# A hybrid decoder layer: constants first, the SWA mask on GpSimd, later FF weight copies, and seven projections of the second group ahead of the scores

### What is the reference?

```python
a = rms_norm(h, g_attn_pre[i])
z = a @ w_in[i]
fq, fk, fv, ff, sq, sk, sv = jnp.split(z, splits, axis=-1)
log_f = jax.nn.log_sigmoid(ff + b_forget[i])
# FoX: 8 heads of 64, causal softmax, logit[t,s] += sum_{s<j<=t} log f_j
fox = forgetting_attention(fq, fk, fv, log_f)
# SWA: 8 query heads, 2 key heads, per block of 128 queries and 256 keys:
#   s = q k / 8 + bias[bucket(dist)];  s = where(0 <= dist < 128, s, -inf)
#   m = max(s, sink);  e = exp(s - m);  denom = sum(e) + exp(sink - m)
swa = sliding_window_attention(sq, sk, sv, swa_sinks[i], rel_bias)
h = h + rms_norm(concatenate([fox, swa]) @ w_out[i], g_attn_post[i])
m = rms_norm(h, g_ff_pre[i])
h = h + rms_norm(square(relu(m @ w_ff1[i])) @ w_ff2[i], g_ff_post[i])
h = h + rms_norm((p[i] @ w_ple[i]) * sigmoid(h @ w_ple_gate[i]), g_ple_post[i])
```

### What was edited?

The small constants (gT, sinks, forget bias, the constant matrices) go from SyncE's queue, behind the loads of x, to ScalarE's queue as its first instructions; the exponential of the sinks follows at once. The bias load comes after the second load of x, the mask load is gone, and the gain row GB is loaded during the slots of group 0. GpSimd writes BM from the bias with two affine selects ahead of its slot loop, and only then issues the FF weight copies, one at every seventh slot from slot 4. VectorE no longer adds bias and mask. In `pre`, ST of group 1 stands after the first eight jobs, and VA x4, VB x2 and KS of group 1 among the projections of group 0. The squares of group 1 on ScalarE stand together in the step ahead of ST.

```diff
@@ -37,8 +37,10 @@
         self.jobs = []
         self.step = []
         pre = [("ST", 0, 0)] + [("VA", 0, i) for i in range(4)] + [("VB", 0, 0), ("VB", 0, 1), ("KS", 0, 0)]
-        pre += [("QS", 0, i) for i in range(4)] + [("FG", 0, 0), ("KF", 0, 0), ("KF", 0, 1), ("FR", 0, 0)]
-        pre += [("KF", 0, 2), ("KF", 0, 3), ("QF", 0, 0), ("ST", 1, 0)] + [("QF", 0, i) for i in range(1, 4)]
+
+        pre += [("ST", 1, 0)] + [("QS", 0, i) for i in range(4)] + [("VA", 1, i) for i in range(4)]
+        pre += [("VB", 1, 0), ("VB", 1, 1), ("FG", 0, 0), ("KS", 1, 0)] + [("KF", 0, i) for i in range(4)]
+        pre += [("FR", 0, 0)] + [("QF", 0, i) for i in range(4)]
         self.npre = len(pre)
         at = {}
         for i, j in enumerate(pre):
@@ -47,6 +49,7 @@
             f = [("VA", T + 1, i) for i in range(4)] + [("VB", T + 1, 0), ("VB", T + 1, 1), ("KS", T + 1, 0)]
             f += [("KF", T + 1, i) for i in range(4)] + [("FG", T + 1, 0), ("QF", T + 1, 0), ("QF", T + 1, 1)]
             f += [("FR", T + 1, 0), ("QF", T + 1, 2), ("QF", T + 1, 3)]
+            f = [j for j in f if j not in pre]
             if T < 2:
                 f += [("ST", T + 2, 0)]
             f += [("QS", T + 1, i) for i in range(4)]
@@ -374,13 +377,6 @@
             def _(sp):
                 for k in range(4):
                     sp.dma_start(out=XS[:, 2 * k:2 * k + 2, :], in_=xs[0, :, 2 * k:2 * k + 2, :]).then_inc(d_x[k], 16)
-                sp.dma_start(out=vw(MH, 63616, 384, F32), in_=cstD[:, :]).then_inc(d_c[0], 16)
-                sp.dma_start(out=G, in_=gT[:, :]).then_inc(d_c[1], 16)
-                sp.dma_start(out=BFt, in_=bfg[:, :]).then_inc(d_c[2], 16)
-                sp.dma_start(out=SK, in_=sinks[:, :]).then_inc(d_c[3], 16)
-                sp.dma_start(out=BSTG[:, 0:2048], in_=biasT[:, :]).then_inc(d_c[4], 16)
-                sp.dma_start(out=BSTG[:, 2048:4096], in_=maskS[:, :]).then_inc(d_c[5], 16)
-                sp.dma_start(out=GB, in_=gR[0:1, :].broadcast_to([128, 1024])).then_inc(d_gb, 16)
 
                 def xload(T):
 
@@ -401,6 +397,7 @@
                                  in_=rD[T, 2 * p:2 * p + 2, :].partition_broadcast(128)).then_inc(d_cb[u % 2], 16)
 
                 xload(1)
+                sp.dma_start(out=BSTG, in_=biasT[:, :]).then_inc(d_c[4], 16)
                 rstore(0)
                 xload(2)
                 cload(0, 0)
@@ -414,6 +411,8 @@
                             sp.dma_start(out=H[:, t, :], in_=xh[128 * t:128 * t + 128, :]).then_inc(d_h[t // 4], 16)
                     cload(T, 2)
                     cload(T, 3)
+                    if T == 0:
+                        sp.dma_start(out=GB, in_=gR[0:1, :].broadcast_to([128, 1024])).then_inc(d_gb, 16)
                     if T < 3:
                         rstore(T + 1)
                         cload(T + 1, 0)
@@ -495,8 +494,14 @@
                     pl.tensor_tensor(H[:, t, :], H[:, t, :], src, ALU.add).then_inc(s_hu, 1)
 
 
+                neg = pl.to_reg(NEG)
+                pl.wait_ge(d_c[4], 16)
+                for t in range(2):
+                    pl.affine_select(out=BM[:, t, :, :], in_=BSTG[:, 1024 * t:1024 * t + 1024].rearrange("p (g x) -> p g x", g=2),
+                                     pattern=[[0, 2], [0, 4], [1 if t else -1, 128]], compare_op=ALU.is_ge, fill=neg,
+                                     base=0 if t else -1, channel_multiplier=-1 if t else 1).then_inc(s_bm, 1)
+
                 nwo = 0
-                neg = pl.to_reg(NEG)
                 for k in range(P.npre, P.nstep):
                     s = P.step[k][0]
                     if s is not None and P.slots[s][0] == "dia":
@@ -505,9 +510,9 @@
                         pl.affine_select(out=SX[r % 2][:, :, 0:128], in_=SX[r % 2][:, :, 0:128],
                                          pattern=[[0, 2], [1, 128]], compare_op=ALU.is_ge, fill=neg, base=0,
                                          channel_multiplier=-1).then_inc(s_sel, 1)
-                    if s is not None and s < 120 and s % 4 == 0 and ncast < 16:
+                    if s is not None and s % 7 == 4 and ncast < 16:
                         cast()
-                    if nwo == 0 and ncast == 16 and s is not None and P.slots[s][1] == 2:
+                    if nwo == 0 and s is not None and P.slots[s][1] == 2:
                         pl.wait_ge(s_pj, last_a(2))
                         pl.dma_start(out=WO[0][:, :, :], in_=w_out[0, :, :, :]).then_inc(d_wo, 16)
                         nwo = 1
@@ -673,6 +678,7 @@
                     s, jobs, pv, ge = P.step[k]
                     if s == 0:
                         pe.wait_ge(s_id, 2)
+                        pe.wait_ge(s_bm, 2)
                     if s is not None:
                         scores(s)
                     for n in jobs:
@@ -864,13 +870,19 @@
                     act.activation(JK.rearrange("p (b x) -> p b x", b=2) if v[0] in ("w", "f") else JK, src, AF.Square,
                                    scale=1.0 / 32, accum_out=VV[:, n:n + 1]).then_inc(s_va, 1)
 
+                act.dma_start(out=G, in_=gT[:, :]).then_inc(d_c[1], 16)
+                act.dma_start(out=SK, in_=sinks[:, :]).then_inc(d_c[3], 16)
+                act.dma_start(out=BFt, in_=bfg[:, :]).then_inc(d_c[2], 16)
+                act.dma_start(out=vw(MH, 63616, 384, F32), in_=cstD[:, :]).then_inc(d_c[0], 16)
+                act.wait_ge(d_c[3], 16)
+                act.activation(SKE, SK, AF.Exp).then_inc(s_sk, 1)
                 for k in range(8):
                     square(0, k)
                 st1 = {}
                 for T in range(1, 4):
                     k0 = P.jstep[("ST", T, 0)]
                     for k in range(8):
-                        st1.setdefault(k0 - 8 + k, []).append((T, k))
+                        st1.setdefault(k0 - 8 + k if T > 1 else k0 - 1, []).append((T, k))
                 rs_at = {P.jstep[("ST", T, 0)] + (1 if T > 1 else 0): T for T in range(4)}
                 sp_at = {P.jstep[("VB", T, 1)] + 1: T for T in range(4)}
                 ft_at = {P.jstep[("FG", T, 0)] + 2: T for T in range(4)}
@@ -894,9 +906,6 @@
                         T = ft_at[k]
                         act.wait_ge(s_ed, P.ev[P.jid[("FG", T, 0)]][1])
                         act.activation(FT[T % 2], RP[:, 4 * T:4 * T + 4, :], AF.Exp, scale=-1.0).then_inc(s_ft, 1)
-                    if k == 2:
-                        act.wait_ge(d_c[3], 16)
-                        act.activation(SKE, SK, AF.Exp).then_inc(s_sk, 1)
 
 
                 for t in range(4):
@@ -1158,13 +1167,11 @@
                                                  ALU.mult, ALU.mult).then_inc(s_nm, 1)
                     if k == 4:
                         dve.wait_ge(d_c[0], 16)
-                        dve.tensor_copy(IDB, IDF)
-                        dve.wait_ge(d_c[4], 16)
-                        dve.wait_ge(d_c[5], 16)
-                        dve.tensor_tensor(BM.rearrange("p t g x -> p (t g x)"), BSTG[:, 0:2048], BSTG[:, 2048:4096],
-                                          ALU.add).then_inc(s_id, 1)
-                        dve.wait_ge(s_id, 2)
+                        dve.tensor_copy(IDB, IDF).then_inc(s_id, 1)
                         dve.wait_ge(s_sk, 1)
+                    if k == P.npre:
+
+                        dve.wait_ge(s_bm, 2)
                     if ge is not None:
                         post(ge, pv)
 
```

More of the change, by code:

```diff
@@ L158, in build_program @@
     biasT = dram("biasT", [128, 2048])
-    maskS = dram("maskS", [128, 2048])
     cstD = dram("cst", [128, 384])
@@ L215, in build_program @@
         HB = [vw(MO, 4096 + 2048 * i, 1024) for i in range(2)]
-        BSTG = vw(MO, 0, 4096, F32)
+        BSTG = vw(MO, 0, 2048, F32)
         A = [vw(MU, 8192 * i, 4096).rearrange("p (k t) -> p k t", k=8) for i in range(2)]
@@ L275, in build_program @@
         s_ms = sem("s_ms")
+        s_bm = sem("s_bm")
         s_sk = sem("s_sk")
@@ L1244 @@
     bk_cur = _t5_bucket(np.clip(dist_cur, 0, None))
-    valid_prev = (dist_prev >= 0) & (dist_prev < 128)
-    valid_cur = (dist_cur >= 0) & (dist_cur < 128)
     biasT = np.zeros((128, 2, 2, 4, 128), np.float32)
-    maskS = np.zeros((128, 2, 2, 4, 128), np.float32)
     for g in range(2):
@@ L1252 @@
             biasT[:, 1, g, sl, :] = rb[bk_cur, 4 * g + sl]
-            maskS[:, 0, g, sl, :] = np.where(valid_prev, 0.0, NEG)
-            maskS[:, 1, g, sl, :] = np.where(valid_cur, 0.0, NEG)
     cst = np.concatenate([(jj <= ii).astype(np.float32), np.ones((128, 128), np.float32),
@@ L1260 @@
                   bfg=tile(f(b_forget)), sinks=tile(f(swa_sinks)), biasT=biasT.reshape(128, 2048),
-                  maskS=maskS.reshape(128, 2048), cst=np.ascontiguousarray(cst))
+                  cst=np.ascontiguousarray(cst))
     in_maps = []
```

### What did one profiled run look like?

How to read it: one execution, slowest core, us unless ns; L and a number is a source line. 1 busy time by engine, 2 the same in 40 slices (tenths; PEclk the granted TensorE clock), 3 DMA queues, 4 the chain that set the end, 5 groups by cost and what they waited for, 6 DMA issues and landing times.

```text
span 1099.8 us, 15915 instructions; the slowest of 8 cores (1085.4 to 1099.8 us)
## 1 busy us (share of the span) xinstructions
PE 904.5 (82%) x5498; PEld 436.7 (40%) x5596; DVE 374.9 (34%) x645; ACT 411.8 (37%) x657; POOL 202.5 (18%) x275
## 2 busy tenths in 40 slices
PE   1348886977888777676899899998999999999994
PEld 0124443533444333333344444444444444444441
DVE  0214454646535342334622213212222122112553
ACT  2003454574656665664232113310331123213553
POOL 1000011010000032324400211012101210123555
PEclk9969998999989888888999999999999999999997
DMA  9960579999900840105643004400341023501222
GB/s 174 145 185 11 142 105 129 153 136 133 138 21 21 206 178 3 57 1 181 260 154 115 1 1 153 153 1 1 115 153 39 0 77 115 108 8 39 96 105 107
DMA packets 17661, 107.76 MB, mean 98 GB/s; under 512 B 2448, under 2 KB 2576, under 8 KB 10160
## 3 DMA queue, kind: packets, MB, share of 16 engines
q1 hardware_dynamic: 14464, 79.45, 21.8%
q0 software_dynamic: 3120, 27.28, 18.4%
HBM read 125.55 MB, written 25.23 MB: 137 GB/s over the span
## 4 chain that ended last, share of the span: by engine, by line
PE 60%; DVE 11%; POOL 8%; issue 8%; DMA 7%; ACT 3%; another core or an unknown queue 2%; POOLq 0%; DVEq 0%; SPq 0%; ACTq 0%
PE ps L548 58%; POOL MH L495 5%; DMA MW<-rscr 4%; DMA MC<-gT 3%; POOL MC L483 2%; DVE MW L1064 2%; DVE MU L1024 2%; DVE MX L1024 2%; DVE MU L1157 2%; PE ps L609 1%; DVE MX L1035 1%; POOL MC L481 1%; PE ps L709 1%; ACT MU L850 1%
## 5 line engine op out<-in xcount | busy, mean ns | idle before, releaser
L548 PE MATMUL ps<-MW,MU 128*128 128x65 bf16 (+1 forms) x2337 | 299.2, 276 | 33.4 <-DVE MU L1109 13.4
L548 PE MATMUL ps<-MO 128*128 128x512 bf16 x1287 | 284.6, 379 | 1.3
L548 PEld LDWEIGHTS ps<-MW,MU 128*128 128x128 bf16 x2360 | 162.0, 100 | 191.0 <-issue 58.6
L548 PEld LDWEIGHTS ps<-MO 128*128 128x128 bf16 x1312 | 128.0, 98 | 153.0
L919 ACT ACTIVATE MU<-ps 128x512 bf16<-128x512 f32 x128 | 76.4, 597 | 183.1 <-PE ps L548 182.7
L1182 DVE TENSOR_TENSOR MU<-MU 128x512 bf16<-128x512 bf16 x128 | 58.7, 459 | 176.4 <-ACT MU L919 176.2
L548 PE MATMUL ps<-MU,MH 128*128 128x512 bf16 x395 | 102.1, 407 | 18.9 <-DVE MC L980 7.3
L1024 DVE SCALAR_TENSOR_TENSOR MX<-ps,MC,MX 128x1024 f32<-128x1024 f32 x32 | 41.1, 1283 | 193.5 <-POOL MC L483 193.5
L864 ACT ACTIVATE MX<-ps 128x1024 bf16<-128x1024 f32 x32 | 32.7, 1021 | 196.2 <-PE ps L548 196.2
L481 POOL TENSOR_TENSOR MC<-MC 128x1 f32<-128x1 f32 x64 | 13.2, 207 | 413.9 <-ACT MX L864 413.9
L505 POOL TENSOR_SCALAR_AFFINE_SELECT MW<-MW 128x256 f32<-128x256 f32 x64 | 26.7, 421 | 336.8 <-DVE MW L1064 336.7
(11 more groups left out here) (100 smaller groups left out, 617.1 us busy)
## 6 DMA issues: line engine op xcount, KB each, us to landing
MO<-w1scr SPq DMA_DIRECT2D x32, 1024.0 KB, 5.2
w1scr<-w_ff POOLq DMA_DIRECT2D x8, 1024.0 KB, 17.3
MW<-rscr SPq DMA_DIRECT2D x16, 512.0 KB, 9.9
w2scr<-w_ff POOLq DMA_DIRECT2D x8, 1024.0 KB, 37.4
MH<-xh SPq DMA_DIRECT2D x16, 512.0 KB, 18.5
MW<-w2scr SPq DMA_DIRECT2D x4, 2048.0 KB, 18.3
y<-MH SPq DMA_DIRECT2D x16, 512.0 KB, 2.6
MH<-xs SPq DMA_DIRECT2D x3, 2048.0 KB, 34.0
```

Source lines behind the costliest of these rows:

```text
L548: return pe.matmul(out, lhsT, rhs, start=start, stop=stop, skip_group_check=True)
```

### How fast was the old version?

| what | us |
|---|---|
| time, median of 3 runs | 1097.97 (1097.27 to 1101.08) |
| the profiled execution, its own time | 1101.28 |
| its span on the slowest core (cores 1085.4 to 1099.8) | 1099.8 |
| TensorE matmul busy | 904.5 (82%) |
| VectorE, ScalarE, GpSimd busy | 374.9, 411.8, 202.5 |
| TensorE's first projection starts | 42.72 |
| TensorE's second run of work starts, then the next | 63.66, 72.97 |
| first score slot (its bias matmul) starts | 103.91 |
| first diagonal slot starts | 123.76 |

### What was predicted before the run?

The start was taken as the bound: TensorE waits for operands, then the SWA bias tile. 11 us from earlier scores plus 8 us from the score slots make 19 us, nothing after the attention: 1079 us, range 1069 to 1091.

### Faster or slower?

Change in run time: -2.3%.

The kernel took 1072.57 us (median of 4 runs, 1072.2 to 1072.9) against 1097.62 us before (1096.42 to 1101.08): 25.05 us less, ratio 0.9765 with a 95% interval of 0.9748 to 0.9783. The span of the profiled execution went from 1099.8 to 1071.2 us on the slowest core; the profiled execution before lay above its median (1101.28 us), so differences between places of these two traces come out some 3 us larger than the difference of the medians. Some executions run in a slower state, in which the cores of one die take several per cent longer, and the medians, ranges and ratios here are of the others.

What follows compares the result with a forecast made beforehand.

Steps and rivals of the forecast that it cites:

- gT and the first projections: At the start: with gT first on ScalarE's queue, scaling near 28 us and first projections near 33 instead of 42.7.
- The copies hold the engines, and x of group 1 comes earlier: Loads at the start: FF weight copies now wait for the bias tile, so x of group 1 lands at about 50 us.
- The term of 11 us: Stretch ahead of the scores: scores start near 93 us instead of 103.9, which is 11 us.
- The score slots: First score slots, where TensorE was dense: seven moved projections leave, 7 x 1.8 is 12.5 us, of which 8 counted.
- The discount: First score slots: only 8 of 12.5 us counted, since the slots then meet ScalarE and the forget-row transfers.
- Nothing after the attention changes: Stages behind the attention: no change, so the total stays 19 us and the time 1079 us.
- The other side: Start and diagonal slots: x of group 1 near 70 us, TensorE idle, forget rows late; 1104 us; chance of slower 0.03.

### Why was the prediction right in sign and size, and where a step of it failed?

The main cause of the 25.05 us is the later issue of the FF weight copies. With them put back as they were, and constants, mask and job order still changed, the kernel took 1105.0 us, 1.0037 of the kernel before. Done alone in the kernel before they gave 19.4 us. The description of the kernel before has these copies hold nothing but GpSimd's own order; they also held the DMA engines. In the changed kernel they act in two places: two copies issued near 5 us held the first loads (put back alone, 16.1 us), and the dense series of the others held the forget rows in the score slots (15.7 us more).

**gT and the first projections.** The prediction said that the scaling would start near 28 us and the first projections near 33. They started at 28.49 and 34.13 us. This part was right, but little of it reaches the end: with the constants alone put back the first projections were 8.3 us late again and the kernel only 3 to 4 us slower, since x of group 1 then landed in 10.3 us and TensorE did not wait for it. That holds with the projections of group 1 moved ahead. With the old job order and late copies, the constants and the new making of the bias tile together were worth 13.1 us (1081.38 against 1068.31 us); no run separates the two.

**The copies hold the engines, and x of group 1 comes earlier.** The prediction put it at about 50 us; it landed at 48.7 us, the eight projections before it ended at 46.3 (forecast 43), the statistics at 53.8 (forecast 54), and the scores started at 93.50 (forecast 93). The term of 11 us measured 10.4. That the copies were the reason is shown by the two early ones alone: TensorE then waits 20.21 us for the same x, and the scores start at 110.39 us. The Trainium skill, "DMA: Bandwidth & Descriptors", section "Queues, rings and completion order", says that each DMA engine takes turns between the queues that have work, one packet at a time. The trace agrees as far as it goes: from 42 to 60 us before the change the casting queue sent 79 packets with 1.69 MB, the other queue 121 packets with only 0.11 MB, 84.7% against 3.5% of the engines' time.

**The score slots: the step that failed.** The prediction took 12.5 us of TensorE work, the seven moved projections, out of the first score slots and counted 8 us for it, because the slots would then meet ScalarE and the forget-row transfers. The slots gave 17.4 us (27.8 at the 32nd diagonal select less 10.4 at the first score), so this term was less than half of what it measured. The discount was wrong: the forget rows landed in 7.3 us and VectorE shows no wait for them up to the 32nd diagonal slot. They did so because the other fourteen copies were spread over every seventh slot, which the prediction gave no price. The time from the first score to the 32nd diagonal select in four kernels, in us, shows that the two parts need each other:

| | copies dense | copies spread |
|---|---|---|
| projections of group 1 in the slots | 157.5 (before) | 154.6 (the changed kernel, projections put back) |
| projections of group 1 ahead of the slots | 158.1 (the changed kernel, copies put back) | 140.0 (after) |

With dense copies the move saves nothing in the slots: the rows took 20.0 us to land and VectorE waited 16.1 us for them, against 18.6 us to land and 4.5 us of waiting in the kernel before. Spreading the copies alone saves 2.9 us there. Both together save 17.4.

What the move saves in the slots beside spread copies (14.5 us) it costs ahead of them (19.7 us): about 10.8 us for the moved work itself, 5.5 us of idle time and 3.4 us of slower matmuls, because the statistics of group 1, which go first, wait for x, and most of group 0's projections queue behind. The prediction did not ask what the start would be with the earlier transfers and without the move: 73.79 us instead of 93.50. With the move undone, 1068.31 us were measured, some 4 us less than the 1072.57 with it. So the 11 us at the start were right for the kernel as it was written, but as a net of an earlier start and a move that spent most of it.

**Nothing after the attention changes.** Right: from the FF's first matmul to the end it is 563.2 us before and 562.3 us after.

**The other side.** It was said that x of group 1 landing near 70 us and late forget rows would end at 1104 us. With the copies as before x landed at 67.4 us, the forget rows took 20.0 us, and the kernel took 1105.0 us. The mechanism exists; this change took its cause away.

### What carries over to other kernels?

A bulk copy that nothing needs for hundreds of microseconds is not free at the start of a kernel: hold it behind the last load that someone waits for, and space it so that the small recurrent transfers find room. When work is moved ahead to fill a wait, ask first whether the same change removes the wait; here the filler itself came to wait for a load, and the order without it measured some 4 us faster. Undo each part alone in the changed kernel as well as doing it alone in the old one: the later copies were worth 19 us in the old kernel and 30 to 32 in the new, because moved work had made the score slots wait for transfers that they had not waited for before.

### What did the runs show of the hardware?

A transfer of 4 KB can be among the slowest. Beside the casting copies the sinks took 56.0 us from issue to landing in the kernel before, and 9.4 us in the kernel after, where they were the second transfer of ScalarE's queue. The Trainium skill, "DMA: Bandwidth & Descriptors", section "Issuing engines are not separate DMA queues", says that transfers of ScalarE, SyncE and GpSimd run on the same 16 engines and interleave, and that several issuers save only issue time. The trace agrees on the sharing, since the copies slowed SyncE's loads. Most of the sinks' gain is their place in the queue. With two early copies issued again they still took only 8.0 us as the second transfer of ScalarE's queue. Behind the loads of x on SyncE's queue, without early copies, they took 38.7 us in the old kernel and 35.9 us in the new one.

Busy DMA engines did not by themselves lower TensorE's clock. In the second group of the kernel before they were 99% busy and the granted clock was 0.95, the same as in the kernel after, where they were 61% busy. With the dense copies and the projections moved, they were 97% busy and the clock was 0.86. What differs is the waiting: VectorE waited 16.1 us for the forget rows there and 4.5 us in the kernel before. From 200 to 210 us TensorE was busy for 5.8 of the 10 us, and from 210 to 220 us the granted clock was 0.59. That the gaps brought the clock down fits this but was not tried alone.
